# A two-layer trunk on eight cores: a fixed interleaving of the opening, and four reorderings further on

### What does this kernel compute?

```python
for layer in range(DEPTH):                      # DEPTH = 2
    shift, scale, gate = adaln(c, ada_w[layer], ada_b[layer])   # silu(c) @ ada_w + ada_b, in thirds
    hn = rmsnorm(h, norm_g[layer]) * (1.0 + scale) + shift
    if layer % 2 == 0:    # proj = hn @ w_in -> s5_u, s5_z, m_in, m_z
        y_s5 = s5_mixer(s5_u, ...) * silu(s5_z)         # chunked scan, gelu, y * sigmoid(y @ w_glu)
        y_m = mlstm_mixer(m_in, ...) * silu(m_z)        # conv, q k v o, gated cell in chunks of 128
        y = concatenate([y_s5, y_m]) @ w_out
    else:                 # proj = hn @ w_in -> q, k, v, z
        q, k = rope_partial(rmsnorm(q)), rope_partial(rmsnorm(k))   # cos and sin of position * frequency
        y = (sliding_window_attention(q, k, v, sinks) * silu(z)) @ w_out
    h = h + gate * y
```

### Which lines change?

1. Opening: the second weight column is loaded in the startup and rounded and split by GpSimd; TensorE takes both columns of one contraction step before the next step and turns a tile three steps ahead; VectorE evacuates three of eight turned tiles, which ScalarE did all before. The 4 MB of weights of the layer's gate, and the sums over them, move from the opening to weight columns 6 and later.
2. Scan tail: the last steps of TensorE, ScalarE and VectorE are reordered, the last two output stores go to the SP queue, and the first slab of the next stage is rounded and split before the scan ends; the Gelu table is loaded there too.
3. Cell tail: the angles of the rotary embedding (a chain of VectorE operations, and two sines on ScalarE) move to the attention's projections; two norms become one.
4. Attention's projections: the silu of z comes before the last two of the tiles (the keys).
5. Attention: ScalarE copies the turned probabilities of step G-2 before the exponentials of step G; six instead of four slabs of the last product are rounded and used early.

```diff
+                sp.dma_start(m.raw1, a["ev_w_in"][0].rearrange("(k p) n -> p k n", p=P)[:, :, P:2 * P]).then_inc(m.raw1_in, 16)
...
-                weights(1)
-                for k in range(KC):
-                    sp.dma_start(m.wg[k], wv[0, k][:, 2 * D:]).then_inc(m.wg_in, 16)
+                def gate_weights(rows):
+                    for k in rows:
+                        if k >= 2:
+                            sp.wait_ge(wg_used, k - 1)
+                        sp.dma_start(wg[k % 2], wv[0, k][:, 2 * D:]).then_inc(wg_in[k % 2], 16)
+
                 for j in range(4):
                     sp.dma_start(xt[3][j], xv[3, :, j]).then_inc(m.x_in[3], 16)
+                weights(2)
...
+                    if n == GATE_AT:
+                        sp.wait_ge(bc_turned, 8)
+                        gate_weights(range(2))
+                    if n == GATE_AT + 1:
+                        gate_weights(range(2, KC))
...
-                    evacuate_and_next(0, k)
-                hi(1)
                 for b in range(NB):
-                    for h in range(2):
-                        if b + 1 < NB:
-                            for k in range(4 * h, 4 * h + 4):
-                                evacuate_and_next(b + 1, k)
-                        if (h, b) == (0, NB - 1):
-                            gate_as_rows()
-                        if (h, b) == (1, NB - 1):
-                            hi(2)
-                        out(h, b)
+                    since = 2 if b == 0 else 0
+                    for k in range(KC):
+                        evacuate(b, k)
+                        if b + 1 < NB and since <= k < since + 4:
+                            square(b + 1, k - since)
+                            if k == since + 3:
+                                root(b + 1)
+                        if b and k == 3:
+                            for n in range(2):
+                                out(n, b - 1)
+                hi(2)
+                for n in range(2):
+                    out(n, NB - 1)
...
+                pool.wait_ge(m.raw1_in, 16)
+                for h, k in enumerate(HALVES):
+                    nc.gpsimd.tensor_copy(whl[1][:, 0, k], m.raw1[:, k]).then_inc(w_hi, 1)
+                    pool.wait_ge(w_hi, 2 + h + 1)
+                    tt(whl[1][:, 1, k], m.raw1[:, k], whl[1][:, 0, k].bitcast(F32), ALU.subtract).then_inc(w_lo, 1)
+                pool.wait_ge(w_lo, 4)
...
-        by_vector = lambda e: e % 2 == 1 or KC <= e < 3 * KC
+        by_vector = lambda e: e % KC in (1, 4, 7)
...
+                    nc.vector.scalar_tensor_tensor(out=by_half(f[e % 2]), in0=by_half(src), scalar=m.moda[:, 0, k:k + 1],
+                                                   in1=m.shift[:, 2 * b:2 * b + 2, k:k + 1].broadcast_to([P, 2, BT // 2]),
+                                                   op0=ALU.mult, op1=ALU.add).then_inc(by_dve, 1)
...
+                for e in range(KC * NB):
+                    b, k = divmod(e, KC)
+                    if e + 1 < KC * NB and by_vector(e + 1):
+                        evacuate(*divmod(e + 1, KC))
                     parts(b, k)
-                    if b + 1 < NB and k == 5:
+                    if b + 1 < NB and k == (5 if b == 0 else 3):
                         scales(b + 1)
...
-                GATE_STEPS = {(1, 0): sum_gate, (2, 0): gate_columns, (2, 2): turn_gate}
-                for b in range(NB):
-                    for n in range(2):
-                        for k in range(KC):
-                            product(n, b, k)
-                            if k % 2 and b + 1 < NB:
-                                turn(b + 1, 4 * n + k // 2)
-                        if (n, b) in GATE_STEPS:
-                            GATE_STEPS[n, b]()
+                AHEAD_BY, BEHIND = 3, 4
+                for e in range(KC * NB):
+                    b, k = divmod(e, KC)
+                    if KC <= e + AHEAD_BY < KC * NB:
+                        turn(*divmod(e + AHEAD_BY, KC))
+                    product(0, b, k)
+                    if b < NB - 1:
+                        product(1, b, k)
+                    elif k >= BEHIND:
+                        product(1, b, k - BEHIND)
+                for k in range(KC - BEHIND, KC):
+                    product(1, NB - 1, k)
                 for n in range(2, NCOL):
                     for b in blocks_of(n):
                         for k in range(KC):
                             product(n, b, k)
-                        if (n, b) in GATE_STEPS:
-                            GATE_STEPS[n, b]()
+                        if n == GATE_AT:
+                            for k in (2 * b, 2 * b + 1):
+                                sum_gate(k)
+                        if (n, b) == (GATE_AT + 2, NB - 1):
+                            gate_columns()
...
+                for j in (LAST - 2, LAST - 1):
+                    for h in range(2):
+                        sp.wait_ge(y_read, 2 * j + h + 1)
+                        sp.dma_start(y_rows(2 * j + h), yo[h]).then_inc(y_out, 16)
...
+                evacuate(LAST - 1)
+                xc(LAST - 2)
+                y(LAST - 2)
+                copy_gates(0)
+                for i in range(SPLIT_AHEAD):
+                    first_slab(i)
+                xc(LAST - 1)
+                y(LAST - 1)
+                nc.scalar.activation(m.stat[:, 4, 0, 0:1], m.stat[:, 0, 0, 0:1], ACT.Gelu_apprx_tanh)
+                copy_gates(1)
...
+                def first_slab(i):
+                    v.wait_ge(m.slab_rounded, i + 1)
+                    nc.vector.tensor_tensor(m.slab_first[i][:, 1], m.slab_raw[i][:], m.slab_first[i][:, 0].bitcast(F32), ALU.subtract).then_inc(m.slab_split, 1)
...
-                act.wait_ge(angles, 1)
-                nc.scalar.activation(m.sin, m.sin, ACT.Sin)
-                nc.scalar.activation(m.cos, m.cos, ACT.Sin).then_inc(tables, 1)
                 act.wait_ge(n_squared, 1)
                 nc.scalar.activation(stat(6, slice(0, 1)), stat(0, slice(0, 1)), ACT.Sqrt)
                 norm_square(NT)
                 for i in range(Q_SLAB + 2, Q_SLAB + 4):
                     slabs.round(act, i)
                 norm_square(NT + 1)
-                norm_root(1, both)
                 norm_square(NT + 2)
-                norm_root(2, third)
+                norm_root(1, every)
...
-                angle_tables()
                 residual(3)
                 for i in range(2):
                     slabs.rest(v, Q_SLAB + i)
                 first_halves()
                 s5_half_of_last()
                 residual(4)
-                norm(1, both)
                 residual_last()
-                norm(2, third)
+                norm(1, every)
...
+                for i in range(Q_SLAB + 6, KV_SLAB + 2):
+                    slabs.round(act, i)
+                act.wait_ge(angles, 1)
+                nc.scalar.activation(m.sin, m.sin, ACT.Sin)
+                nc.scalar.activation(m.cos, m.cos, ACT.Sin).then_inc(tables, 1)
+                for i in range(KV_SLAB + 2, KV_SLAB + 6):
...
+                for i in range(Q_SLAB + 6, Q_SLAB + 8):
                     slabs.rest(v, i)
+                angle_tables()
+                for i in range(KV_SLAB, Z_SLAB + 1):
+                    slabs.rest(v, i)
+                v.wait_ge(tables, 1)
...
+                act.wait_ge(sd_ready, 2)
+                nc.scalar.activation(m.stat[:, 4, 3, 0:1], m.stat[:, 0, 0, 0:1], ACT.Silu)
                 for p in range(2, TILES):
+                    if p == KC:
+                        act.wait_ge(z_used, KC // 2)
+                        for n in range(2):
+                            nc.scalar.activation(m.zt[:, 2 * n:2 * n + 2].rearrange("p n t -> p (n t)"), bank[n][:], ACT.Silu).then_inc(z_read, 1)
                     high(p)
                     if p in (4, 6):
                         slabs.round(act, Z_SLAB + 4 + p // 2)
-                act.wait_ge(z_used, KC // 2)
-                for n in range(2):
-                    nc.scalar.activation(m.zt[:, 2 * n:2 * n + 2].rearrange("p n t -> p (n t)"), bank[n][:], ACT.Silu).then_inc(z_read, 1)
...
-EARLY, ROUND_FROM = 4, 7
+EARLY, ROUND_FROM = 6, 7
...
-                    if G_ < STEPS:
-                        exps(G_)
+                    if 2 <= G_ < STEPS + 2:
+                        turned(G_ - 2)
                     if G_ in (4, 5):
                         act.wait_ge(z_used, KC // 2)
                         nc.scalar.activation(z_pair(G_ - 4), m.po[0][G_ - 4][:], ACT.Tanh, scale=0.5).then_inc(z_tanh, 1)
-                    if 2 <= G_ < STEPS + 2:
-                        turned(G_ - 2)
+                    if G_ < STEPS:
+                        exps(G_)
```

(90 more changed lines are left out.)

177 lines of the change are left out of this document (82 added, 95 removed).

### What did one profiled run look like?

One profiled execution on the slowest core, in us unless ns is written; L12 is line 12 of the kernel. 1 busy time (PEld: TensorE's weight loads), 2 busy tenths in 40 slices (PEclk: granted clock), 3 DMA queues, 4 the chain that ended last, 5 costly groups with the idle time before them and its releaser, 6 DMA issues. The chain is left out here.

```text
span 1161.4 us, 16573 instructions; the slowest of 8 cores (1136.5 to 1161.4 us)
## 1 busy us (share of the span) xinstructions
PE 1023.6 (88%) x5809; PEld 824.2 (71%) x5809; DVE 771.1 (66%) x1493; ACT 480.5 (41%) x1006; POOL 408.2 (35%) x560
## 2 busy tenths in 40 slices
PE   1669999899999899999999588987899889899867
PEld 0347888888878677777777387776788677787745
DVE  5766275467577498777778578367748768548464
ACT  3376524222222122332223365544644464543561
POOL 0310010235577487777777327212111000111220
PEclk9778878999999899999999789899999989899889
DMA  7980524536545656556665676679916433343012
GB/s 232 311 251 28 117 57 99 125 115 167 146 146 158 176 160 181 163 157 169 174 166 154 198 214 212 187 209 292 260 54 163 134 115 110 105 132 91 19 37 72
DMA packets 191106, 175.85 MB, mean 151 GB/s; under 512 B 58456, under 2 KB 160896, under 8 KB 189872
## 3 DMA queue, kind: packets, MB, share of 16 engines
q1 hardware_dynamic: 125248, 119.98, 36.6%
q10 hardware_dynamic: 61888, 39.88, 12.0%
q0 software_dynamic: 3888, 14.95, 5.0%
HBM read 132.73 MB, written 42.03 MB: 150 GB/s over the span
## 5 line engine op out<-in xcount | busy, mean ns | idle before, releaser
L1028 PE MATMUL pg<-hT,w_hl 128*128 128x512 f32 (+1 forms) x384 | 156.0, 406 | 10.2 <-DVE w_hl L911 6.2
L1030 PE MATMUL pg<-hT,w_hl 128*128 128x512 f32 (+1 forms) x384 | 150.3, 391 | 0.0
L1029 PE MATMUL pg<-hT,w_hl 128*128 128x512 f32 (+1 forms) x384 | 150.1, 391 | 0.0
L1141 PE MATMUL p_bank<-hT,w_hl 128*128 128x512 f32 x256 | 104.6, 408 | 5.1 <-PEq L627 5.1
L1142 PE MATMUL p_bank<-hT,w_hl 128*128 128x512 f32 x256 | 101.1, 395 | 0.0
L1704 DVE TENSOR_TENSOR slab_parts<-slab_raw,slab_parts 128x1024 fp32r<-128x1024 f32 (+1 forms) x80 | 75.1, 964 | 38.8 <-ACT slab_parts L1697 37.9
L1143 PE MATMUL p_bank<-hT,w_hl 128*128 128x512 f32 x256 | 100.4, 392 | 0.0
L911 DVE TENSOR_TENSOR w_hl<-w_raw,w_hl 128x512 fp32r<-128x512 f32 x48 | 36.3, 781 | 91.8 <-ACT w_hl L700 91.7
L1028 PEld LDWEIGHTS pg<-hT,w_hl 128*128 128x128 f32 x384 | 77.5, 202 | 27.2 <-issue 8.7
L1759 POOL DMA_DIRECT2D ada_and_rows<-in_ada_w x64 | 33.2, 523 | 153.0 <-DVE ada_and_rows L1767 114.4
L1030 PEld LDWEIGHTS pg<-hT,w_hl 128*128 128x128 f32 x384 | 77.3, 201 | 11.2
(11 more groups left out here) (605 smaller groups left out, 2577.4 us busy)
## 6 DMA issues: line engine op xcount, KB each, us to landing
w_raw<-in_ev_w_in SPq DMA_DIRECT2D x50, 256.0 KB, 3.8
ada_and_rows<-in_ada_w POOLq DMA_DIRECT2D x64, 192.0 KB, 6.2
arena<-in_ada_w SPq DMA_DIRECT2D x8, 1024.0 KB, 21.6
u_d<-stage ACTq DMA_DIRECT2D x32, 256.0 KB, 3.4
s5w_d<-gate_sums ACTq DMA_DIRECT2D x32, 256.0 KB, 3.8
s_region<-u_d SPq DMA_DIRECT2D x64, 128.0 KB
s_wt<-s5w_d SPq DMA_DIRECT2D x32, 256.0 KB
m_d<-m_blk ACTq DMA_DIRECT2D x32, 256.0 KB, 4.1
```

The lines of the kernel that those rows point to most:

```text
L1028: nc.tensor.matmul(out, w[:, 0, k, :], x[:, 0, k, :], start=(k == 0), stop=False)
L1029: nc.tensor.matmul(out, w[:, 0, k, :], x[:, 1, k, :], start=False, stop=False)
L1030: last = nc.tensor.matmul(out, w[:, 1, k, :], x[:, 0, k, :], start=False, stop=(k == KC - 1))
L1141: nc.tensor.matmul(out, w(0, k), x(0, k), start=(k == 0), stop=False)
```

### What were the times without the change?

| | before |
|---|---|
| times of three runs | 1163.22, 1214.82, 1146.59 us (median 1163.22) |
| the profiled execution | 1163.21 us; span 1161.4 us, the slowest of 8 cores (1136.5 to 1161.4) |
| TensorE matmul busy | 1023.6 us, 88% |
| VectorE busy | 771.1 us, 66% |
| ScalarE busy | 480.5 us, 41% |
| GpSimd busy | 408.2 us, 35% |
| granted TensorE clock, by core | 0.927 to 0.956 |

### What was predicted before the run?

TensorE, busy for 88% of the span, was taken to bound the kernel, so only its idle stretches could be won. The terms 8 + 4 + 2 + 3 = 17 us took 1163 to 1146 us, range 1124 to 1165.

### Faster or slower?

New time over old: 0.9891, so faster.

| | before | after |
|---|---|---|
| median of 24 runs each | 1160.84 us | 1148.46 us |
| ratio, 95% interval | | 0.9891 [0.9861, 0.9921] |
| the profiled execution | 1163.21 us | 1139.88 us |
| spans of its cores | 1136.5 to 1161.4 us | 1119.7 to 1138.1 us |
| granted clock of its cores | 0.927 to 0.956 | 0.955 to 0.961 |

The kernel is 12.4 us faster by the medians. Medians are over all executions, while each ratio leaves out the executions that ran clearly longer at a lower clock. The profiled executions differ by 23 us, but that isn't the change's doing alone: cores 0 to 3 of the profile before ran a part of the time at a lower granted clock, and the slowest core is one of them.

The account below looks back on a forecast made before the run.

Parts of the forecast that it names:

- opening: Kernel start: both columns per step put five steps of products before the second block's turn, regaining 8 of 14.2 us.
- scan tail: Scan's end: of the 10.4 us wait for the first split slab, 4 us won; the output's gelu remains.
- attention: Attention: copies of turned probabilities come earlier, ahead of the exponentials, winning 3 us of 7.6 us of waits.
- the seams between the stages: Starts of projections and attention: waits lose 3 of 11.3 us, the moved angles give some back; 2 us counted for both.
- the sums of the gate: Opening: the gate's sums only move; no cost was counted for them.
- The feared outcome: GpSimd's late second-column split and copies delaying exponentials cancel the reordering's gain, angles add 5 us before queries: about 1170 us.

Follow-up runs that it names:

- the last part: The cell's, attention's projections' and attention's edits put into the kernel before, without the opening and scan tail edits: 1146.36 us, ratio 0.9968 [0.9943, 0.9993].

### Why the gain came, and which terms of the forecast were off

The change took 12.4 us off the kernel (1160.84 to 1148.46 us, ratio 0.9891 [0.9861, 0.9921]), where 17 us were forecast. The main cause is a sum of independent removals of waits of TensorE. By the median lengths of the stages, with each part put alone into the kernel before: the opening 5.5 us (316.1 to 310.6), the scan tail 2.4 us (479.7 to 477.3 over the scan, the mixing and the first part of the cell), and the cell's end, the attention's projections and attention together 5.4 us (288.7 to 283.3 over the last three stages). These add up to 13.3 us. With all parts together the same stretches shrink by 6.7, 3.2 and 5.4 us, 15.3 us in all. So each part gives its share without the others, to within 2 us.

The time forecast, 1146 us, lies closer to the measured 1148.46 us than its terms do to theirs, and that is in part luck. It was counted from 1163 us, where the median of before is 1160.84 us, and of its four terms three were too large (opening, scan tail, attention) and one too small (the seams between the stages).

The opening was forecast at 8 us of the 14.2 us that TensorE waited for the second block's first tile (10.3 us) and the first split tile (3.9 us). It gave 5.5 us, or 4.9 us from the 315.5 us of the six cores of before that had an even clock. The mechanism was right: the second block's first transposition used to stand behind products of one column only, and both columns taken step by step put 30 matmuls ahead of it in place of 6. With TensorE's old order put back into the new opening, the stage took 325.2 us in place of 310.6. What was missed is what the same edits cost. The transposition itself came later, 16.0 to 18.8 us after the first product in place of 13.7, so a wait of 2.8 to 5.6 us remained of 10.3, and the waits for split tiles didn't shrink (3.8 to 6.2 us in place of 3.9). Two things made the transposition late. GpSimd now splits the second weight column and makes its tables beside VectorE, whose four scalings of the tokens took 3.92 us in place of 2.74 on the three cores that got their tokens first; with GpSimd's tables held back they took 2.74 us, the transposition came at 13.1 us on the three cores with the earliest tokens, and the stage was about 3 us shorter there. And on most cores the tokens land later (ScalarE waited 1.5 to 6.6 us for them on six of eight cores, and not at all before). That the second column's load, now ahead of them in the queue, is to blame is argued and wasn't tried.

The forecast also let the sums of the gate move at no cost. They have one: their weights are now loaded later, behind which TensorE waited up to 4.4 us in the new kernel (median 1.3 us of eight cores) and up to 5.0 us with the opening alone, and nowhere before. Whether the stage is shorter by as much without these waits wasn't tried.

The Trainium skill, "SBUF — State Buffer", section "Who interferes with whom", has VectorE, in the modes in which a cast or a scaling uses both of its port pairs, and GpSimd lock each other out of a shared pair, the later one being blocked for the whole instruction. The trace agrees: a cast of a tile on VectorE that began 0.01 us after an operation of GpSimd of 1.26 us, which split the second column, took 1.54 us, and the same cast took 0.41 us once GpSimd had stopped.

The scan tail was forecast at 4 us. Its first product did come 5.7 us earlier, as the first slab was ready and the 10.4 us of waiting for it became 6.4 us for the input. Some 3 us of that were given back in the next stage: its later slabs are loaded only when that stage has begun, behind its other inputs. On core 4, with the scan tail's part alone, their load started 1.3 us earlier and ScalarE's wait for them grew from 6.0 to 9.7 us; over all cores the load started 3.9 us earlier by the medians, still less than 5.7. TensorE's wait for what ScalarE makes there, 3.4 to 4.9 us on four cores before and 7.2 to 7.3 us on the other four, was 7.1 to 7.2 us on all with that part alone. So 2.4 us remained by that kernel alone, and about 3 us by the four kernels with this part (476.5 to 477.4 us) against the four without (479.5 to 481.2 us); the term missed the next wait behind the one it removed.

The seams between the stages were forecast at 2 us: 3 us for fewer norms and the earlier table load of the silu, less 1 us for the moved angles. They gave 3.8 us: 1.5 us at the cell's end (124.9 to 123.4) and 2.3 us in the projections (86.8 to 84.5). The stage that took in the angles became shorter, so VectorE's extra work for them showed no cost on TensorE's path; at the start of both stages TensorE's waits fell from 6.2 to 4.8 us and from 5.1 to 2.5 us. How the 3.8 us split between the norm, the silu and the angles wasn't tried.

Attention was forecast at 3 us and gave 1.6 (77.0 to 75.4). The copies ahead of the exponentials gave 2.8 us: with the old order put back into the new kernel the stage took 78.5 us and not 75.7. The rest of that part took about 1.5 us back; the forecast had no term for it. On seven of eight cores with the old order put back, a new wait of 1.3 us for a slab ahead of the last product is about that much. That the extra early slabs cause it wasn't tried by itself.

The feared outcome, a slower kernel through GpSimd's late split and late exponentials, half existed: GpSimd did delay the opening, but inside a stage that had won more.

The time of the whole kernel shows less than the stages do, since the slowest of eight cores sets it and a pair of cores with a lower clock often is the slowest. With the opening alone the kernel took 1154.46 us, ratio 0.9984 [0.9931, 1.0036]; with the scan tail alone 1156.34 us, ratio 1.0048 [1.0030, 1.0065], a slower kernel. Only the last part showed a gain by itself, with 1146.36 us, ratio 0.9968 [0.9943, 0.9993]. Multiplied, these three ratios give 1.000, and the whole change has 0.9891. So the split into parts rests on the lengths of the stages, and on the cores with a mean clock above 0.943, whose median span was 1143.9 us before and 1140.2, 1141.4 and 1139.8 us with the three parts. Why every execution with the scan tail alone had a pair at a lower clock stays open, and whether the change itself makes that rarer or more frequent isn't shown.

### What carries over to other kernels?

When a wait is removed, find the next thing that the same engine needs and what sets its time; the scan's tail won 5.7 us at its first product and kept 2.4 to 3, as the loads behind it were tied to the start of the next stage. When work is moved to a later place, look there for the loads that it needs: the gate's sums cost nothing where they stood and up to 4.4 us of waiting where they went. Work that is moved to an engine that looked idle can slow its neighbour: check the durations of the neighbour's operations on the path, and not only its share of busy time. For changes of a few microseconds on eight cores, compare the lengths of stages core by core, beside the granted clock, ahead of the time of the slowest core.

### What did the runs show of the hardware?

A pair of cores (0 and 1, 2 and 3, or 6 and 7 in these traces) can sit for a stretch at a granted clock of 0.81, between the two levels of 1.2 and 2.4 GHz, while others run at 1.00. These are windows of core 1 of the kernel before: window, time, PE, PEld, VectorE, ScalarE and GpSimd busy, clock, DMA, GB/s.

```profile
110.00:130.00 20.00, 20.00 (x92) 16.79 (x91) 8.85 (x15) 15.23 (x29) 0.00 (x0) 0.81 0.26 63
...
250.00:300.00 50.00, 48.73 (x275) 41.25 (x274) 30.69 (x37) 14.18 (x31) 31.71 (x43) 1.00 0.57 152
```

and this is core 3 in the same execution:

```profile
110.00:130.00 20.00, 20.00 (x98) 16.59 (x97) 6.73 (x11) 14.34 (x27) 0.00 (x0) 1.00 0.45 115
```

TensorE was busy for all 20 us on both. The opening took 327.1 and 329.7 us on cores 0 and 1, and 313.0 to 317.4 us on the six others, so the pair's clock alone is worth 12 to 14 us there, about as much as this whole change. It came in the opening in some executions and late in others: with the opening alone, the attention's projections took 94.9 us on cores 6 and 7 at a clock of 0.81, and 86.6 to 87.2 us on the rest.

The Trainium skill, "TensorE: Matmul & The Clock Gate", section "Seeing it yourself", describes a current limiter that takes a whole die to 13/16 of the full clock. The level agrees with the 0.81 of the rows. The reach isn't always the die: here two of its four cores had it while the two others stood at 1.00, and the measurement decides. In another execution, with the opening alone, all four cores of a die had a mean clock of 0.80 and took 1238 to 1243 us, the four others 1131 to 1143 us at 0.95.
